# Experts' rows in one store, attention scores in alternating row halves, reordered mixer, and products of zeros at its waits

**Trace summary.** How to read it: one execution, slowest core, us unless ns; L and a number is a source line. 1 busy time by engine, 2 the same in 40 slices (tenths; PEclk the granted TensorE clock), 3 DMA queues, 4 the chain that set the end, 5 groups by cost and what they waited for, 6 DMA issues and landing times. The chain is left out here.

```text
span 1491.8 us, 19220 instructions
## 1 busy us (share of the span) xinstructions
PE 1451.6 (97%) x6703; PEld 1197.0 (80%) x6703; DVE 1187.2 (80%) x974; ACT 1008.9 (68%) x910; POOL 23.7 (2%) x30
## 2 busy tenths in 40 slices
PE   8989999999989899999999999999999999999997
PEld 6868888877877688888888888888888888888875
DVE  6886545557877788888888888888888888888995
ACT  6656344456656677777777777777777777777765
POOL 3000000000000000000000000000000000000100
PEclk9989999999989999999999999999999999999999
DMA  9814555544514699999999999999999999999980
GB/s 352 330 57 168 199 195 174 193 169 152 190 57 170 232 371 376 368 371 371 355 371 375 377 378 369 384 338 379 376 376 373 379 350 369 375 367 381 425 322 29
DMA packets 65806, 445.39 MB, mean 299 GB/s; under 512 B 7586, under 2 KB 7784, under 8 KB 13928
## 3 DMA queue, kind: packets, MB, share of 16 engines
q1 hardware_dynamic: 60328, 431.13, 75.8%
q0 software_dynamic: 2992, 9.50, 1.6%
q10 hardware_dynamic: 2448, 4.26, 0.8%
HBM read 434.90 MB, written 9.96 MB: 298 GB/s over the span
## 5 line engine op out<-in xcount | busy, mean ns | idle before, releaser
L322 DVE TENSOR_TENSOR w_lo<-raw,w_hi 128x2048 fp32r<-128x2048 f32 x409 | 929.1, 2280 | 203.8 <-ACT w_hi L316 203.1
L316 ACT ACTIVATE w_hi<-raw 128x2048 fp32r<-128x2048 f32 x409 | 779.4, 1910 | 287.9 <-PE ps L333 282.8
L331 PE MATMUL ps<-w_hi,x_hi 128*128 128x512 f32 (+1 forms) x1184 | 470.0, 397 | 16.0 <-DVE w_lo L322 6.3
L333 PE MATMUL ps<-w_hi,x_lo 128*128 128x512 f32 (+1 forms) x1184 | 461.0, 389 | 0.0
L332 PE MATMUL ps<-w_lo,x_hi 128*128 128x512 f32 (+1 forms) x1184 | 460.5, 389 | 0.0
L331 PEld LDWEIGHTS ps<-w_hi,x_hi 128*128 128x128 f32 x1184 | 224.4, 189 | 65.1 <-DVE w_lo L322 10.3
L333 PEld LDWEIGHTS ps<-w_hi,x_lo 128*128 128x128 f32 x1184 | 223.9, 189 | 46.9
L332 PEld LDWEIGHTS ps<-w_lo,x_hi 128*128 128x128 f32 x1184 | 224.4, 190 | 42.9
L331 PE MATMUL ps<-w_hi,ff_hi 128*128 128x512 f32 x528 | 205.7, 389 | 1.4 <-DVE ff_lo L1234 1.4
L333 PE MATMUL ps<-w_hi,ff_lo 128*128 128x512 f32 x528 | 205.6, 389 | 0.0
L332 PE MATMUL ps<-w_lo,ff_hi 128*128 128x512 f32 x528 | 205.5, 389 | 0.0
(11 more groups left out here) (268 smaller groups left out, 780.6 us busy)
## 6 DMA issues: line engine op xcount, KB each, us to landing
raw<-moe_w_gu_d SPq DMA_DIRECT2D x224, 1024.0 KB, 6.9
raw<-moe_w_down_d SPq DMA_DIRECT2D x112, 1024.0 KB, 7.3
raw<-ffn_w_gu_d SPq DMA_DIRECT2D x22, 1024.0 KB, 4.7
raw<-w_in_d SPq DMA_DIRECT2D x18, 1024.0 KB, 4.8
raw<-ffn_w_down_d SPq DMA_DIRECT2D x11, 1024.0 KB, 4.7
raw<-w_out_d SPq DMA_DIRECT2D x8, 1024.0 KB, 6.8
raw<-ple_w_gate_d SPq DMA_DIRECT2D x8, 1024.0 KB, 4.9
y_rows<-zeros POOLq DMA_DIRECT2D x1, 4608.0 KB, 38.6
```

The source lines that it names most:

```text
L316: nc.scalar.activation(w_hi[:, c % SPLIT, 0:w], raw[:, c % RING, 0:w], ACT.Copy).then_inc(hi_ready, 1)
L322: nc.vector.tensor_tensor(w_lo[:, c % SPLIT, 0:w], raw[:, c % RING, 0:w], w_hi[:, c % SPLIT, 0:w].bitcast(F32), ALU.subtract).then_inc(lo_ ...
L331: nc.tensor.matmul(acc, xh, wh, start=start, stop=False)
L333: return nc.tensor.matmul(acc, xl, wh, start=False, stop=stop)
```

**Old kernel.**

| what | us |
|---|---|
| median of 3 runs (lowest, highest) | 1494.98 (1493.73, 1495.72) |
| the profiled execution, its own time | 1493.63 |
| its span in the profile | 1491.8 |
| TensorE busy (share of the span) | 1451.6 (97%) |
| VectorE busy | 1187.2 (80%) |
| ScalarE busy | 1008.9 (68%) |
| TensorE waiting for VectorE's `w_lo`, 520 to 1340 us, six times | 2.7 |
| ScalarE waiting for TensorE before `w_hi`, the same stretch | 170.2 |
| layer 0: input projection, mixer, start of the output projection | about 20 to 88, 88 to 101, from 101 |
| layer 1: the same | about 360 to 426, 426 to 440, from 440 |
| the experts | about 490 to 1455 |

**Reference program.**

```python
for i in range(DEPTH):
    z = rmsnorm(h, norm_mix_g[i]) @ w_in[i]
    (c_a, c_g, d_q, d_k, d_v, g_q, g_k, g_v, g_r, g_z) = jnp.split(z, split_at, axis=-1)
    y_conv = conformer_conv(c_a, c_g, ...)          # 31 taps, layer norm, silu
    y_diff = diff_attention(dq, dk, dv, lam, ...)   # 4 heads, two softmaxes each, their difference
    y_gla = gla_mixer(g_q, g_k, g_v, g_r, g_z, ...) # chunks of 64, state carried
    h = h + jnp.concatenate([y_conv, y_diff, y_gla], axis=-1) @ w_out[i]
    hn = rmsnorm(h, norm_ffn_g[i])
    h = h + (swiglu(hn, ...) if i % 2 == 0 else moe_swiglu(hn, router_w, moe_w_gu, moe_w_down))
    h = h + sigmoid(rmsnorm(h, ple_norm_g[i]) @ ple_w_gate[i]) * (p[i] @ ple_w_up[i])
return rmsnorm(h, final_norm_g)
```

**Patch.**

- An expert's rows are copied to `y_row` by one activation and stored by one transfer, issued two weight tiles later; `yc` and `ysq` share that memory.
- The scores run through heads outside and softmaxes inside, so that products on array rows 0 to 63 and 64 to 127 alternate; the mask product is over 64 rows. The exponentials of row tile 0 are kept in `z` in place of `probs`.
- In the last block of the input projection the scores of row tile 1 and the transposes of row tile 0 stand inside its two tiles; the taps all run before the mixer; two splits of output-projection tiles move; ScalarE copies `aT` first in the mixer.
- 2, 3, 2 and 4 products of zeros (512 columns each) are put at four places of the mixer, in each layer.
- The 21 small VectorE operations that find the rows of each token (`places`) move from before the first expert into the blocks of the seventh.

```diff
@@ -157,6 +157,8 @@
         cst = sb("cst", [K_END])
         h = sb("h", [TT, D])
         uT = sb("uT", [2, TAPS - 1 + SEQ])
+        with nc.sbuf_tensor("y_row", [P, D], F32) as y_row:
+            pass
         yc = sb("yc", [2, SEQ])
...
         MIX_TILES = ((0, 1), (1, 1), (0, 0), (1, 0))
         O_BANK, OT_BANK = (4, 6), (3, 4)
 
+        def prob(t, c, i):
+
+            if t == 0:
...
                            ).then_inc(frow_landed, 16)
 
-            pool.wait_ge(rows_placed, 1)
+            pool.wait_ge(rows_placed, 2)
...
                         act.wait_ge(gzT_ready, l + 1)
                         nc.scalar.activation(gzT[0:RANK, :], ps[0:RANK, 5, SEQ:2 * SEQ], ACT.Copy).then_inc(gzT_copied, 1)
-                    split_hi(act, c + 3)
+                    if b < 5:
+                        split_hi(act, c + 3)
                     if b == 1:
                         if l == 0:
...
                         nc.scalar.activation(g_abs[:, :, :], g_abs[:, :, :], ACT.Ln, bias=1.0).then_inc(gln_ready, 1)
                     if b == 5:
 
+                        exps(l, 1)
                         act.wait_ge(rev_ready, l + 1)
                         nc.scalar.activation(g_exp[:, :, :], ps[:, 5, 0:SEQ].rearrange("p (t n) -> p t n", t=2), ACT.Exp,
                                              scale=1.0 / TAU).then_inc(gexp_ready, 1)
                         nc.scalar.activation(decay[:, :], ps[:, 5, SEQ:SEQ + 4], ACT.Exp, scale=1.0 / TAU).then_inc(gexp_ready, 1)
                         probs_T(l, 0)
-                        exps(l, 1)
+                        split_hi(act, c + 3)
 
                     act.wait_ge(tile_used, c + 2)
                     s = 2 * (b % 2)
...
@@ -594,13 +603,11 @@
                             nc.scalar.activation(lam_exp[:, :, :], lam_exp[:, :, :], ACT.Exp).then_inc(vec_ready, 1)
 
             def exps(l, t):
-
-                n = P * (t + 1)
                 for c in range(2):
                     act.wait_ge(neg_max_ready, 3 * l + t + (c if t else 0) + 1)
                     for i in range(HEADS):
                         m = HEADS * c + i
-                        nc.scalar.activation(probs[:, m, 0:n], score(t, c, i), ACT.Exp, bias=neg_max[:, t, m:m + 1],
+                        nc.scalar.activation(prob(t, c, i), score(t, c, i), ACT.Exp, bias=neg_max[:, t, m:m + 1],
                                              accum_out=row_sum[:, t, m:m + 1]).then_inc(exp_ready, 1)
 
             def probs_T(l, t):
...
                                      ACT.Copy, scale=vcol[:, l, V_SUB:V_SUB + 1]).then_inc(mixhi_ready, 1)
 
             def mixer(l):
+                probs_T(l, 1)
                 act.wait_ge(gqT_ready, l + 1)
                 nc.scalar.activation(gqT[:, :], ps[:, 2, 0:SEQ], ACT.Copy, scale=GLA_DK ** -0.5).then_inc(gqT_copied, 1)
                 o_square(l, 0)
-                probs_T(l, 1)
                 o_std_(l, 0)
                 o_square(l, 1)
                 o_std_(l, 1)
...
 
             def rows_out(n):
 
-                for half in range(2):
-                    nc.scalar.activation(y_parts[half], ps[:, 4 + half, :], ACT.Copy).then_inc(m_yhi, 1)
-                    act.wait_ge(m_yhi, n * 2 + (half + 1))
-                    act.dma_start(y_rows[bass.ds(n * P, P), 512 * half:512 * half + 512], y_parts[half]).then_inc(y_landed, 16)
+                nc.scalar.activation(y_row[:, :].rearrange("p (m n) -> p m n", m=2), ps[:, 4:6, :], ACT.Copy).then_inc(m_yhi, 2)
+
+            def rows_store(n):
+
+                act.wait_ge(m_yhi, n * 2 + 2)
+                act.dma_start(y_rows[bass.ds(n * P, P), :], y_row[:, :]).then_inc(y_landed, 16)
 
             def gate_of(c, r):
                 act.wait_ge(tile_used, nth(c, r))
...
                 rows_out(n)
                 split_hi(act, T_MOE + 7, g)
                 gate_of(T_MOE + 5, g)
-                for c in range(8, 12):
+                split_hi(act, T_MOE + 8, g)
+                rows_store(n)
+                for c in range(9, 12):
                     split_hi(act, T_MOE + c, g)
 
             def plain_block(g):
...
                 with act.Fori(1, N_MB - 2) as j:
                     plain_block(g0 + j)
-                act.wait_ge(y_landed, n * 32 + 32)
+                act.wait_ge(y_landed, n * 16 + 16)
...
                     nc.vector.tensor_tensor(x2[:, t], rot[:, 2, t], rot[:, 3, t], ALU.add).then_inc(rope_done, 1)
 
 
-            TAPS_FIRST, TAPS_SECOND = (0, 8, 8, 4, 8, 2), (0, 10, 0, 5, 0, 4)
...
                         nc.vector.tensor_tensor(g_pre[:, :, :], ps[:, 5, 0:SEQ].rearrange("p (t n) -> p t n", t=2),
                                                 b_gate[:, l, :].rearrange("p (o n) -> p o n", o=1).broadcast_to([P, TT, P]),
                                                 ALU.add).then_inc(gbias_ready, 1)
-                    if b == 5:
-                        row_max(l, 1)
-                    split_lo(dve, c + 3)
+                    if b < 5:
+                        split_lo(dve, c + 3)
                     if b == 0:
                         dve.wait_ge(z_ready, 8 * l + Z_DONE[0])
                         nc.vector.tensor_tensor(z[:, :, 0:C_G], z[:, :, 0:C_G], z[:, :, C_G:2 * C_G],
...
                         dve.wait_ge(uT_copied, l + 1)
                     taps(l, n, n + TAPS_FIRST[b])
                     n += TAPS_FIRST[b]
-                    if b == 5:
-                        differences(l, 1)
                     if b == 4:
 
                         dve.wait_ge(gln_ready, l + 1)
@@ -1004,22 +1012,26 @@
                                                        op0=ALU.min, op1=ALU.subtract).then_inc(la_ready, 1)
                     if b == 2:
                         rope(l)
-                    if b < 5:
+                    if b < 4:
                         split_lo(dve, c + 4)
                     if b == 1 and l == 0:
                         lambda_dots()
+                    taps(l, n, n + TAPS_SECOND[b])
+                    n += TAPS_SECOND[b]
                     if b == 4:
+                        row_max(l, 1)
                         if l == 0:
                             lambdas()
                         differences(l, 0)
-                    taps(l, n, n + TAPS_SECOND[b])
-                    n += TAPS_SECOND[b]
-                return n
+                    if b == 5:
+                        differences(l, 1)
+                        split_lo(dve, T_OUT[l])
+                assert n == 2 * TAPS
 
             def row_max(l, t):
                 n = P * (t + 1)
                 for c in range(t + 1):
-                    dve.wait_ge(scores_ready, 3 * l + t + c + 1)
+                    dve.wait_ge(scores_ready, 4 * l + (3 + c if t else 2))
                     if t:
                         bank = (0, 6)[c]
...
 
             def differences(l, t):
 
-                n = P * (t + 1)
                 dve.wait_ge(exp_ready, 2 * HEADS * (TT * l + t + 1))
                 s0, s1 = row_sum[:, t, 0:HEADS], row_sum[:, t, HEADS:]
...
                                                     op0=ALU.mult, op1=ALU.mult))
                 for i in range(HEADS):
...
@@ -1073,7 +1084,7 @@
                 lower_mix(l, part, slice(2, 6), ps[:, OT_BANK[t], :].rearrange("p (j n) -> p j n", j=4),
                           vcol[:, l, V_SUB:V_SUB + 1], slice(t * P, (t + 1) * P))
 
-            def mixer(l, n):
+            def mixer(l):
 
                 dve.wait_ge(gexp_ready, 2 * l + 2)
                 dve.wait_ge(z_ready, 8 * l + 8)
@@ -1082,8 +1093,6 @@
                     nc.vector.tensor_scalar(kx_half[:, :, half, :], z[:, :, C_GK:C_GV], cst[:, K_HALF + half:K_HALF + half + 1],
                                             None, ALU.mult).then_inc(kx_ready, 1)
                 o_sums(l, 0)
-                taps(l, n, n + 2)
-                n += 2
 
                 for c in range(4):
                     if c % 2 == 0:
@@ -1104,16 +1113,13 @@
                         o_scale(l, 0)
...
                         o_scale(l, 0)
                     if c == 2:
                         o_sums(l, 1)
-                taps(l, n, n + 1)
                 o_scale(l, 1)
-                taps(l, n + 1, n + 2)
                 lower_o(l, 0, 0)
 
                 dve.wait_ge(gsq_ready, l + 1)
...
                 nc.vector.tensor_tensor(silu_g[:, :].rearrange("p (t n) -> p t n", t=2),
                                         silu_g[:, :].rearrange("p (t n) -> p t n", t=2), z[:, :, C_GR:C_GZ],
                                         ALU.mult).then_inc(gon_ready, 1)
-                taps(l, n + 4, 2 * TAPS)
+                split_lo(dve, T_OUT[l] + 1)
                 lower_mix(l, 2, slice(6, 8), ps[:, 6, :].rearrange("p (j n) -> p j n", j=2), vcol[:, l, V_GLA:V_GLA + 1])
 
...
                     scalar=float(P), in1=place, op0=ALU.mult, op1=ALU.add))
```

(100 more changed lines are left out.)

**Forecast.** TensorE was taken to set the pace nearly everywhere. Gains of 8 + 5 + 3 + 2.5 = 18.5 us off 1495, less about 2 us, gave 1478 us, with a range of 1471 to 1487.

**Effect.** The edit saved 1.6% of the run time.

| | us |
|---|---|
| before, median of 4 runs (lowest, highest) | 1495.32 (1493.73, 1495.72) |
| changed, median of 4 runs (lowest, highest) | 1470.38 (1468.84, 1471.84) |
| ratio, 95% interval | 0.9835 (0.9820 to 0.9849) |
| profiled execution of the changed kernel: time, span | 1470.69, 1468.9 |
| difference of the two spans | 22.9 |

The change makes the kernel 24.9 us faster by the medians; 17 us had been forecast, and 1470.4 lies just under the range of 1471 to 1487.

The account below looks back on a forecast made before the run.

Parts of the forecast that it names:

- Scores: Score and mask products of both layers: overlapping row halves and part of the clock's cost come back, 4 us a layer, 8.
- Mixer and order: Mixer: fewer taps on VectorE's chain and zeros holding the clock give 2.5 us a layer net of the zeros, 5.
- Experts: Expert stage: 3 us at the first store and 2.5 us at the other experts.
- The term for the seven experts behind the first: Other experts: the shorter copy removes most of the 2.7 us the table shows for six of them, 2.5 us.
- The first expert: First store: ScalarE's late split and TensorE's 2.56 us wait behind VectorE's small operations both go, 3 us.
- Deduction: About 2 us taken off the gain for products of zeros and spread-out small operations that stand in the way.

**Why the forecast had the direction right and the size wrong.**

**The main cause of the gain.** Of the 22.9 us between the spans, 14.9 come from the two input projections, mixers and output projections, and the runs split them in two. With the new scores alone (products on alternating row halves, mask over 64 rows) the kernel before reached the output projection's transposes of layer 1 at 453.93 us in place of 462.77, 8.8 us sooner. With the new order and the scores as before it reached them at 457.64, 5.1 us sooner. With both, at 447.83, 14.9 us sooner, 1.0 us more than the two together. The scores are the larger part; with them alone the kernel took 1483.7 us against 1494.5, of which 1.5 us lie at the first expert, as said below.

**How it gains.** First by overlap, which here means that products on the two row halves of the array run at the same time: 16 score records take 2.00 us in the changed kernel, and 8 took 1.99. The Trainium skill, page "TensorE: Matmul & The Clock Gate", section "Part 3: Packing small matmuls — row/col tiling", says that small products can be placed on different tiles of the array and run at once; this trace agrees, at two for the time of one. At full clock the scores and masks of row tile 1 need 2.44 us in the changed kernel and 5.19 with the old scores. Those of row tile 0 need 1.59 us, from 58.64 to 60.23, where they needed 3.49. This is the changed kernel:

```profile
58.64 1.16 PE L1667 MATMUL ps<-xn 64*128 64x128 f32 x16
59.63 0.60 PE L1673 MATMUL ps<-cst 64*128 64x256 f32 x4
```

and this the first and the last line of the same work in the kernel before:

```profile
58.72 1.16 PE L1633 MATMUL ps<-xn 64*128 64x128 f32 x8
61.52 0.69 PE L1638 MATMUL ps<-cst 1*128 1x256 f32 x2
```

That is 2.75 + 1.90 = 4.65 us in a layer, 9.3 in both.

Then by the clock: before, it stood at half for a good part of 76 to 84 us (mean 0.62) and again behind the mixer (0.86, then 0.92). Summed over 76 to 112 us, (1 - clock) x length is 0.38 x 8 + 0.03 x 12 + 0.14 x 8 + 0.08 x 8 = 5.2 us for layer 0. This is an upper estimate of what the falls cost, as TensorE also waits in these stretches. The fall at the scores goes with the new scores alone (1.00 in 76 to 84 us) and stays with the new order alone (0.79); the fall behind the mixer stays with the new scores alone (0.79 in 96 to 104 us) and goes with the new order alone, which had its zeros (1.00). Each part mends the fall beside it. The two gains don't add up in full, because new waits stand against them: with the new scores alone TensorE waits 3.3 us more in layer 0.

**Scores: forecast 8 us, measured 8.8.** The forecast took overlap and clock together for 8 us, 3.5 us a layer of it as overlap. Alone the new scores gave 8.8, and undoing them in the changed kernel cost 9.8 us. The size of this step held, its shares less: the overlap is 4.65 us a layer, and what the clock gave back went into new waits for the most part. The forecast also read the slow times, 2.95 us for four products and 1.22 for their masks, as those of both series; the first took 1.99 and 0.71. What it had not seen is the mask: with the products in series but the mask over 64 rows the kernel took 4.0 us more than the changed one, with the mask over one row as well 9.8 us. So 5.8 of the 9.8 us hang on 12 mask records in each layer being 64 rows high or one: on 64 rows of their own half they run between the score products of the other half, and with one row they did not, and the clock fell.

**Mixer and order: forecast 5 us net, measured 5.1 alone, 6.1 beside the new scores.** The size held, but one reason given was wrong. The forecast credited the zeros with holding the clock. Without them the kernel took 1470.35 us, the same as 1470.38, waits of 1.46 and 1.56 us came back, and the clock still stayed at 1.00. With the new scores in place it is the reordering that holds the clock there: with the new scores, no zeros and the old order the clock was 0.79 in 96 to 104 us, with the new scores, no zeros and the new order 1.00. Which of the moved operations does it was not tried.

**Experts: forecast 5.5 us, measured 9.7. This is the step that failed.** The term for the seven experts behind the first was put at half its size: 2.5 us forecast, 5.3 measured. The forecast read 2.7 us off the table of waits, from a stretch that holds six of these seven experts. In the kernel before, the gate activations of ScalarE are 16.79 us apart, but 17.43 and 16.88 at the start of an expert, so each lost 0.73, 5.1 in seven; in the changed kernel the distance at the second expert is 16.78. With only the two copies and two stores put back the kernel took 4.1 us more, 5.1 us in the experts of its trace. ScalarE's timeline at the second expert of the kernel before:

```profile
612.59 0.60 ACT L808 ACTIVATE z<-ps 128x512 f32<-128x512 f32 x1 [0.80 <-PE ps L333]
...
628.20 1.92 ACT L316 ACTIVATE w_hi<-raw 128x2048 fp32r<-128x2048 f32 x1 [0.68 <-ACT ysq L802]
630.02 0.58 ACT L808 ACTIVATE z<-ps 128x512 f32<-128x512 f32 x1
```

The table's 2.7 us in six waits, 0.45 each, is too low for a plain reason: back-to-back products start 0.23 us apart but are recorded as 0.39 long, so a gap of the starts by 0.61 us more than usual shows as 0.45 of idle time. That explains most of the difference to 0.73. The distance of a repeating instruction has no such bias.

The first expert was put at 3 us, the wait that the trace showed (2.56) and a little; it gave 4.4. Behind that wait the clock was 0.83 over 10 us in the kernel before, 1.7 us more. With only the small operations put back the kernel took 2.6 us more and the clock stayed at 1.00; with only the two stores put back nothing was lost there. But the two together don't always bring the fall: the kernel before with nothing but the new scores has both at this place and a wait of 2.58 us, its clock stayed at 1.00, and it lost 3.0 us where the kernel before lost 4.5. So the 3 us were right for the wait, and the other 1.5 us are a fall of the clock that one of two traces shows. Its cause is open.

**Deduction: forecast 2 us, measured 1.8, for another reason: luck.** The 2 us were meant for zeros and spread-out small operations. The zeros cost 0.9 us in both layers by the traces, which is already inside the 14.9, and nothing by the medians. The 1.8 us were lost in the router and gather stage, whose code the change does not touch: over 8 us at the gather the clock was 0.87 before and 0.70 after. From the transposes in layer 1's output projection to the first gate activation 32.8 us pass in the two traces with the old order. With the new order it is 34.2 to 34.6 us in five of six traces, and 32.9 in the sixth, the one with the two stores. So whether the change brings this loss or chance does is open. The Trainium skill, page "TensorE: Matmul & The Clock Gate", section "What's actually happening", says that the number of slow products of one kernel differs from run to run. Four executions of the changed kernel agree: their mean granted clocks are 0.994 to 0.997, and the lowest goes with the longest time (1471.84 us).

**The sum.** 14.9 + 9.7 - 1.8 = 22.8 us by the traces against 16.5 forecast (8 + 5 + 5.5 - 2). Of the 6.3 us between them 2.8 are the later experts, 1.4 the first, 1.9 the two layers and 0.2 the deduction. The medians show 24.9 us, 2 us more than the two profiled spans.

**What to carry to other kernels.**

Price a wait by the distance between two passes of a repeating instruction with and without it, not by the idle time in the table of waits, and look at the granted clock in the ten microseconds behind it. A fall that only one trace shows is not yet a price: a wait of the same length elsewhere in these runs was followed by none. Where small products stand between full ones, look for those that use few rows: giving each half of the array its own, mask products too, was worth more here (9.8 us; the overlap alone comes to 9.3) than moving the work around them (6.1 us). Products of zeros are worth a run without them: here they changed nothing.

**What the runs showed of the hardware.**

- Score products on rows 0 to 63 and 64 to 127 in turns: 16 records in 2.00 us, against 8 in 1.99 us in series.
- Four mask records over one row take 0.71 us; eight over 64 rows, four on each half, take 0.61 us.
- Behind a wait of the same length at the same place of the program the clock fell in one trace and not in another: at the first expert 0.83 over 10 us after 2.56 us, and 1.00 after 2.58 us, with the same stores and the same small operations.
- Behind the mixer the clock fell in both layers of the two traces with the old order (0.65 to 0.86 in its lowest stretch of 7 or 8 us, after a wait of 1.6 us), and in neither layer of the six with the new order, in one of which the wait is 1.56 us. The work ahead of the wait differs; which part of it counts is open.
- TensorE shows as busy for 8.00 of 8.00 us at a mean granted clock of 0.62, in a stretch of score products over 64 rows, mask products over one row and the weight products behind them.
